# Splits made five rows ahead, the u_a rows moved forward, and the merge bias added by TensorE, in an eight-core hybrid decoder step

## The chip, the cores and the metric

One Trainium2 chip, all 8 NeuronCores of it. One launch runs one program on every core; each core reads a small integer and branches into one of two roles. The metric is the device time in microseconds of the slowest core.

## The reference, cut to what matters

One layer of a decoder trunk over 512 prompt tokens and 64 sampled tokens, model width 2048. The input `x` is multiplied by `w_in` (2048 x 12288), whose columns give `u_a`, `gate_a` (1024 each), `u_b`, `gate_b`, `m_a` and `m_b` (2048 each). Then:

```
pooled diff of u_a -> pool_w -> * pool_scale * silu(gate_a)              = y_a   (T x 1024)
conv of u_b (4 taps) -> r, i = sigmoid(block matmuls) -> a, b -> scan h  (T x 2048)
y_b = h * silu(gate_b)
g_a = sigmoid(m_a + b_merge[0]),  g_b = sigmoid(m_b + b_merge[1])
merged = g_a * (y_a @ w_proj_a) + g_b * (y_b @ w_proj_b)
y = layernorm(alpha * x + merged @ w_out)
```

The recurrence `h` runs over the whole sequence, so a core that owns late tokens has to compute `u_b`, the convolution, the gates and the scan for earlier tokens too. Everything is float32.

## The kernel before, in words

Seven cores are "long" (`r.halves` is true): each owns 64 prompt tokens, and computes `u_b` and its recurrence for 512 token columns. One core (core 7) is "short": it owns 64 prompt tokens and all sampled tokens and has no history. The change concerns both lists in the planner only where `r.halves` is set, so it is a change of the long cores.

**Work units.** The u_b part is 16 channel tiles `n` of 128 channels, each split into 8 ticks; a tick is two 128-deep products, each made of three matmuls of 128x512 on rounded parts (`hi*hi`, `hi*lo`, `lo*hi`; lines 589 to 591). The weights arrive as two blocks of 512 KB for each tile, `("u_b", n, 0)` and `("u_b", n, 1)`, and ahead of its use each block is split: ScalarE copies it into `hi` (line 720), VectorE subtracts into `lo` (line 867). TensorE then waits for `lo`. There are two `hi` buffers.

The other weights are 208 "row" blocks of 512 KB, used as the moving operand: `gate_b`, `u_a`, `gate_a`, `m_a`, `proj_a`, `m_b`, `proj_b`, `out`, in units of 8 blocks (4 for `proj_a`) that make one panel of 512 columns. Except for `u_a`, a row step on a long core is two matmuls whose stationary operand has 64 columns: the even 128-deep slice goes to the lower 64 PSUM partitions and the odd one to the upper 64 (line 648), and the two halves are added afterwards: ScalarE copies the upper half into `low` (line 783), VectorE adds the lower half to it (line 1034). A `u_a` row is two matmuls with 80 stationary columns into the same partitions (line 643). The profile records each of these float32 matmuls as two.

**The order.** The class `Plan` writes one list of steps that all engines follow. For each tile `n` come the 8 u_b ticks, the gates of tile `n-1` after the second tick (lines 601 to 603), then a burst of about 11 row steps (4 ahead of tile 1, 10 ahead of tile 2), and small "turns" (transposes, line 693; the pooling products, line 677) at the end of a u_b tile or, for the first one, after tick 0 of tile 2. Each later task (copy of `u_b` out of PSUM, convolution, tanh of the gates, scan, the sum and the use of a finished unit) is hung behind a step, and each engine executes its tasks in that order, splits included: a split sits ahead of the tasks of its step. The split of `("u_b", n, 0)` stands at tick 4 of tile `n-1`; that of `("u_b", n, 1)` at tick 0 of tile `n`.

**The stream.** SyncE issues all weight blocks in the planner's order. 16 slots hold row blocks and 4 hold u_b blocks, and a load waits until TensorE has used the block that had its slot; 12 more slots open near the end. Small loads (the gate weights, `mean`, `ident`, `pool_w`) are issued by ScalarE in its own order. The merge bias is loaded by SyncE in eight broadcasts of one 512-column row to 64 partitions, and VectorE adds it to the upper half (line 1026), and then the lower half (line 1028).

Of the kernel before, what the change touches and what calls it, by code (L numbers as in the profile page):

```python
# [23 lines left out]
P = 128  # L24
# [48 lines left out]
BETWEEN = [("gate_a", 0, 0), ("gate_a", 1, 0), ("mix", 0, 0), ("gate_b", 1, 0), ("mix", 1, 0), *(("m_a", p, 0) for p in range(PANELS)),  # L73
           ("gate_b", 2, 0), *(("proj_a", p, 0) for p in range(PANELS)), ("m_b", 0, 0), ("gate_b", 3, 0), *(("m_b", p, 0) for p in range(1, PANELS)),
           *(("proj_b", p, 0) for p in range(PANELS))]
LONG_UNITS = [("gate_b", 0, 0), ("gate_b", 1, 0), ("u_a", 0, 0), ("u_a", 1, 0), ("gate_a", 0, 0), ("gate_a", 1, 0), ("mix", 0, 0), ("gate_b", 2, 0), ("mix", 1, 0),
              *(("m_a", p, 0) for p in range(PANELS)), ("gate_b", 3, 0), *(("proj_a", p, 0) for p in range(PANELS)), *(("m_b", p, 0) for p in range(PANELS)),
              *(("proj_b", p, 0) for p in range(PANELS))]
LAST = [("proj_b", p, 1) for p in range(PANELS)] + [("out", p, 0) for p in range(PANELS)]
# [6 lines left out]
RECUR = {"decay_parts": 1, "gated": 1, "less": 2, "root": 4, "decay": 5, "drive": 7, "scan": 7, "y_b": 8}  # L86
OUT_EARLY = 4
ROW_TICK = 0.06
GATES_AT = {(1, 3): 0} | {(n + 1, 1): n for n in range(1, DT - 1)}
WITH_N = {"small_hi": -3, "small_load": -1, "copy_ub": 0, "conv": 0.12, "conv_split": 0.36, "gate_tanh": 2, "decay_parts": 2, "gated": 2, "less": 3, "root": 3,  # L90
          "decay": 4, "drive": 4, "scan": 5, "y_b": 6}
# [15 lines left out]
class Plan:  # L107
# [128 lines left out]
    def ranks(self):  # L236
# [125 lines left out]
def inputs_of(r):  # L362

    s = {"x_rows": (P, PW) if r.halves else (r.tok, D),
         "keep": (P, r.starts), "mean": (r.xo, GROUPS, r.tok)}
    if not r.older:
        s |= {"x_own": (P, DT, r.xo)}
    else:
        s |= {"x": (X_PARTS, P, X_K * r.u)}
    if r.samples:  # L370
        s |= {"conv_hist": (P, DT, r.samples * CH), "h_init": (P, DT, r.samples), "pool_hist": (r.samples * HIST, PW),
              "mean_hist": (r.samples * HIST, GROUPS, r.tok)}
    return s
# [136 lines left out]
def sync_program(sp, nc, r, b, plan, s, io, landed):  # L510

    def x_own(part):
        k = own_tiles(part)
        sp.dma_start(b.x_own[:, k, :], io[r.name + "_x_own"][:, k, :]).then_inc(x_own_landed(s)[part], 16)

    for j, block in enumerate(plan.blocks):
        kind, *which = block
        if j < FIRST_STREAMED:
            continue
        if not r.older and block == ("u_b", 0, 1):  # L520
            for part in range(OWN_PARTS):
                x_own(part)
        if plan.raw[j] == WARM_SLOT and plan.raw_count[j] == 1:
            sp.wait_ge(s.warm, 1)
            sp.wait_ge(s.table_loaded, 1)
        before = plan.raw_before[j]
        if before is not None and plan.blocks[before][0] == "x":
            wait_lo(sp, plan, s, before)
            sp.wait_ge(s.x_kept, plan.blocks[before][1] + 1)
        elif before is not None:  # L530
            sp.wait_ge(s.block_used, plan.done[before])
        raw = raw_block(b, plan, j)
        if kind == "x":
            sp.dma_start(raw, io[r.name + "_x"][which[0]]).then_inc(landed[plan.raw[j]], 16)  # L534
            if which[0] == HEAD_LOADS:
                sp.dma_start(b.params[:, :], io["params"]).then_inc(s.params_landed, 16)
                sp.dma_start(b.small_raw[:, :], io["lru_w"][0]).then_inc(s.small_landed, 16)
                sp.dma_start(b.keep[:, :], io[r.name + "_keep"]).then_inc(s.keep_landed, 16)
        elif kind == "u_b":
            sp.dma_start(raw, io["ub_w"][UB_PARTS * which[0] + which[1]]).then_inc(landed[plan.raw[j]], 16)  # L540
        else:
            sp.dma_start(raw, io["row_w"][row_offset(*which)]).then_inc(landed[plan.raw[j]], 16)  # L542
            kind, p, h = which
            if kind in ("m_a", "m_b") and h == BIAS_WITH:
                m = p + (PANELS if kind == "m_b" else 0)
                if m >= 2:
                    sp.wait_ge(s.row_val, plan.merge_units[m - 2] + 1)
                lanes = slice(OWN, P) if r.halves else slice(0, r.tok)
                sp.dma_start(b.bias[lanes, m % 2, :], io["b_merge"][m].partition_broadcast(lanes.stop - lanes.start)).then_inc(s.bias_landed, 16)
# [12 lines left out]


def tensor_program(pe, nc, r, b, plan, s, ps, landed):
# [29 lines left out]
    def gates(n):  # L594
# [8 lines left out]
            ins = pe.matmul(ps[:, bank, 0:r.xe], lo, b.conv_x_hi[:, :], start=False, stop=True)  # L603
        ins.then_inc(s.gates_done, 1)

    def row(u, kind, p, h):
        j = plan.at["block", "row", kind, p, h]
        blocks = row_blocks(kind, plan.units[u][2])
# [20 lines left out]
        for a in range(2):  # L629
# [73 lines left out]
def scalar_program(act, nc, r, b, plan, s, ps, io, landed):  # L703
# [70 lines left out]
        act.activation(b.root[:, :], b.half[:, :], ACT.Sqrt, scale=0.25).then_inc(s.root_ready, 1)  # L774

    def sum_(u):
        if not r.halves or plan.units[u][0] in ("u_a", "m_a", "m_b"):
            return
        j = plan.at["block", "row", *plan.units[u][:2], row_blocks(plan.units[u][0], plan.units[u][2])[-1]]
        act.wait_ge(s.block_used, plan.done[j])  # L780
# [37 lines left out]
    for i in range(len(plan.behind)):  # L818
# [6 lines left out]
        elif i == plan.at["u_b", 0, UB_TICKS - 1]:  # L825
            act.dma_start(b.mean[:, :, :], io[r.name + "_mean"]).then_inc(s.pool_landed, 16)
            act.dma_start(b.ident[:, :], io["ident"][0:tok, 0:tok]).then_inc(s.ident_landed, 16)
            act.dma_start(b.pool_w[:, :, :, :], io["pool_w"]).then_inc(s.pool_landed, 16)
        for what, *which in plan.behind[i]:
            if what in do:  # L830
                do[what](*which)
# [12 lines left out]
def vector_program(dve, nc, r, b, plan, s, ps):  # L844
# [152 lines left out]
    def sum_(u):  # L997
# [22 lines left out]
        if kind in ("m_a", "m_b"):  # L1020
            m = plan.merge_units.index(u)
            dve.wait_ge(s.bias_landed, 16 * (m + 1))
            dve.wait_ge(s.block_used, plan.done[j])
            if r.halves:
                dve.wait_ge(s.row_val, u)
                dve.tensor_tensor(b.low[0:tok, :], ps[OWN:P, BANK_ROW[u % 2], :], b.bias[OWN:P, m % 2, :], ALU.add).then_inc(s.row_low, 1)
                dve.wait_ge(s.row_low, plan.lows[u])
                dve.tensor_tensor(b.val[0:tok, u % 2, :], src, b.low[0:tok, :], ALU.add).then_inc(s.row_val, 1)
            else:
                dve.tensor_tensor(b.val[0:tok, u % 2, :], src, b.bias[0:tok, m % 2, :], ALU.add).then_inc(s.row_val, 1)  # L1030
            return
        if r.halves:
            dve.wait_ge(s.row_low, plan.lows[u])
# [350 lines left out]
```

## Time and profile before

| | |
|---|---|
| median of 3 runs | 474.91 us (471.47, 474.91, 480.61) |
| the profiled execution, its own time | 474.03 us |
| its slowest core (core 2), span | 472.2 us |
| the other long cores | 465.7 to 472.0 us |
| the short core (core 7) | 451.1 us |
| TensorE busy on core 2 | 427.4 us, 91% |
| VectorE, ScalarE, GpSimd busy | 249.6, 182.7, 35.8 us |
| read from HBM by core 2 | 135.96 MB, 289 GB/s over the span |

The span runs from the first to the last instruction of a core; the device time was 1.8 us over the longest span. All rows below are of core 2, the slowest, unless they name another. The ends of TensorE's matmuls are modelled, so the starts are what to read: from one start to the next is the pace. PEclk 1.00 is the higher of the two clock levels, 2.4 GHz, and 0.50 is 1.2 GHz.

### The profile page before, as it was taken

The page shows a single profiled execution, that of the slowest core. Times are in us where ns is not written, and L with a number is a line of the kernel's source. Part 1 is how long each engine was busy: PE and PEld are TensorE (multiplying, and loading weights), DVE is VectorE, ACT ScalarE, POOL GpSimd, SP SyncE. Part 2 cuts the span into 40 slices and gives each one's busy share as a digit, 9 for nine tenths or more (in the row PEclk, how much of TensorE's full clock was granted, in tenths as well). Part 3 has the DMA queues.
Part 4 walks back from the last instruction along what each step waited for, and adds up shares of the span by engine and source line. Part 5 has one row for each costly group of instructions (what it writes and reads, how often), then busy time and mean ns, then how long its engine had stood idle before and what let it go on. Part 6 is the DMA issues. An engine that isn't in the chain of part 4 may idle for free.

```text
span 472.2 us, 5096 instructions; the slowest of 8 cores (451.1 to 472.2 us)
## 1 busy us (share of the span) xinstructions
PE 427.4 (91%) x1780; PEld 237.4 (50%) x1780; DVE 249.6 (53%) x369; ACT 182.7 (39%) x244; POOL 35.8 (8%) x68
## 2 busy tenths in 40 slices
PE   7779929999999999999999999999999998699950
PEld 3447317356384747473847465655656473123200
DVE  3626374517236455647384665647372946553424
ACT  3612434314243545353345453544536442421100
POOL 1310100000001000001011010100000000000002
PEclk9999978999999999999999999999999999979995
DMA  7999999891986989999999999999999999999922
GB/s 210 324 344 328 309 345 324 229 323 58 285 284 196 316 283 303 273 314 253 315 326 339 340 319 306 344 340 316 330 306 314 295 324 340 342 324 326 339 69 49
DMA packets 40019, 137.01 MB, mean 290 GB/s; under 512 B 4787, under 2 KB 7075, under 8 KB 39730
## 3 DMA queue, kind: packets, MB, share of 16 engines
q1 hardware_dynamic: 37106, 131.82, 86.6%
q10 hardware_dynamic: 2480, 3.11, 2.2%
q0 software_dynamic: 400, 1.67, 1.4%
q8 instruction: 17, 0.28, 0.2%
q14 instruction: 16, 0.13, 0.1%
HBM read 135.96 MB, written 0.62 MB: 289 GB/s over the span
## 4 chain that ended last, share of the span: by engine, by line
PE 74%; DMA 12%; DVE 6%; SPq 3%; ACT 2%; issue 2%; DVEq 0%; ACTq 0%
PE ps L648 28%; PE ps L589 12%; PE ps L590 11%; PE ps L591 11%; PE ps L643 6%; DMA sb_all_raw<-ub_w 5%; DMA sb_long_tail_raw<-row_w 4%; DMA sb_all_raw<-long_x 3%; PE ps L601 2%; PE ps L602 2%; PE ps L603 2%; SPq L542 1%; SPq L534 1%; PE ps L693 1%; DVE sb_long_conv_x L916 1%
## 5 line engine op out<-in xcount | busy, mean ns | idle before, releaser
L589 PE MATMUL ps<-sb_long_x_s,sb_long_hi 128*128 128x512 f32 x256 | 105.1, 410 | 7.8 <-DVE sb_long_x_s L867 5.0
L590 PE MATMUL ps<-sb_long_x_s,sb_long_hi 128*128 128x512 f32 x256 | 102.2, 399 | 0.0
L591 PE MATMUL ps<-sb_long_x_s,sb_long_lo 128*128 128x512 f32 x256 | 102.1, 399 | 0.0
L648 PE MATMUL ps<-sb_all_raw,sb_long_x_own 128*64 128x512 f32 x448 | 100.3, 595 | 0.0
L589 PEld LDWEIGHTS ps<-sb_long_x_s,sb_long_hi 128*128 128x128 f32 x256 | 48.8, 190 | 33.8 <-issue 10.0
L648 PEld LDWEIGHTS ps<-sb_all_raw,sb_long_x_own 128*64 128x64 f32 x448 | 32.4, 137 | 58.8 <-issue 58.4
L867 DVE TENSOR_TENSOR sb_long_lo<-sb_all_raw,sb_long_hi 128x1024 fp32r<-128x1024 f32 x32 | 39.0, 1218 | 30.9 <-ACT sb_long_hi L720 30.8
L591 PEld LDWEIGHTS ps<-sb_long_x_s,sb_long_lo 128*128 128x128 f32 x256 | 48.8, 191 | 11.8
L590 PEld LDWEIGHTS ps<-sb_long_x_s,sb_long_hi 128*128 128x128 f32 x256 | 48.8, 191 | 10.9 <-issue 0.2
L932 DVE SCALAR_TENSOR_TENSOR sb_long_gx<-sb_long_i_tanh,sb_long_conv_x 128x512 f32<-128x512 f32 x16 | 11.1, 692 | 67.9 <-ACT sb_long_i_tanh L762 67.9
L761 ACT ACTIVATE sb_long_r_tanh<-ps,sb_long_bias_ri 128x512 f32<-128x512 f32 x16 | 11.0, 689 | 84.4 <-PE ps L603 79.8
L720 ACT ACTIVATE sb_long_hi<-sb_all_raw 128x1024 fp32r<-128x1024 f32 x32 | 33.5, 1047 | 23.1 <-DMA sb_all_raw<-ub_w 23.1
L1136 POOL TENSOR_TENSOR sb_long_small_lo<-sb_long_small_raw,sb_long_small_hi 128x256 fp32r<-128x256 f32 x16 | 16.3, 1019 | 303.4 <-ACT sb_long_small_hi L736 303.4
L916 DVE SCALAR_TENSOR_TENSOR sb_long_conv_x<-sb_long_conv_ext,sb_long_params,sb_long_conv_x 128x512 f32<-128x512 f32 x48 | 35.9, 748 | 1.4
L783 ACT ACTIVATE sb_long_low<-ps 64x512 f32<-64x512 f32 x22 | 13.0, 593 | 55.9 <-PE ps L648 55.3
L754 ACT ACTIVATE sb_long_conv_x_hi<-sb_long_conv_x 128x512 fp32r<-128x512 f32 x16 | 10.1, 630 | 53.8 <-DVE sb_long_conv_x L916 53.8
L648 PE MATMUL ps<-sb_all_raw,sb_long_yb_s 128*64 128x512 f32 x104 | 24.0, 613 | 4.3 <-DVE sb_long_val L1034 4.3
L643 PE MATMUL ps<-sb_all_raw,sb_long_x_own 128*80 128x512 f32 x64 | 27.9, 593 | 0.0
L744 ACT ACTIVATE sb_long_conv_ext<-ps 128x512 f32<-128x512 f32 x16 | 9.6, 597 | 40.4 <-PE ps L591 26.2
L972 DVE TENSOR_TENSOR_SCAN sb_long_root<-sb_long_decay,sb_long_gx 128x512 f32<-128x512 f32 x16 | 21.6, 1348 | 0.1
L1034 DVE TENSOR_TENSOR sb_long_val<-ps,sb_long_low 64x512 f32<-64x512 f32 x18 | 12.3, 682 | 16.9 <-ACT sb_long_low L783 16.7
L774 ACT ACT_TABLE_LOAD x16 | 20.5, 1283 | 0.3
(106 smaller groups left out, 421.1 us busy)
## 6 DMA issues: line engine op xcount, KB each, us to landing
sb_all_raw<-row_w SPq DMA_DIRECT2D x190, 512.0 KB, 13.4
sb_all_raw<-ub_w SPq DMA_DIRECT2D x32, 512.0 KB, 12.7
sb_long_tail_raw<-row_w SPq DMA_DIRECT2D x18, 512.0 KB, 15.9
sb_all_raw<-long_x SPq DMA_DIRECT2D x8, 512.0 KB, 9.1
sb_long_small_raw<-lru_w ACTq DMA_DIRECT2D x15, 128.0 KB, 6.4
sb_long_pool_w<-pool_w ACTq DMA_DIRECT2D x1, 1024.0 KB, 12.9
sb_long_bias<-b_merge SPq DMA_DIRECT2D x8, 128.0 KB, 11.2
sb_long_tanh_a<-ln_g POOLq DMA_DIRECT2D x1, 512.0 KB, 6.5
```

The costliest lines, as they stand in the source:

```text
L589: pe.matmul(out, hi, b.x_s[:, k, 0:r.u], start=k == 0, stop=False)
L590: pe.matmul(out, hi, b.x_s[:, k, r.u:], start=False, stop=False)
L591: ins = pe.matmul(out, lo, b.x_s[:, k, 0:r.u], start=False, stop=k == DT - 1)
L643: ins = pe.matmul(bank[0:r.xo], b.x_own[:, k, :], w, start=first and a == 0, stop=last and a == 1)
L648: ins = pe.matmul(out, x, w, start=begin, stop=end)
L720: act.activation(dst, src, ACT.Copy).then_inc(s.hi_ready, 1)
L774: act.activation(b.root[:, :], b.half[:, :], ACT.Sqrt, scale=0.25).then_inc(s.root_ready, 1)
L783: act.activation(b.low[to, :], ps[of, BANK_ROW[u % 2], :], ACT.Copy).then_inc(s.row_low, 1)
L867: dve.tensor_tensor(dst, src, f32(hi), ALU.subtract).then_inc(s.dve_lo, 1)
L916: ins = dve.scalar_tensor_tensor(out=b.conv_x[:, :], in0=b.conv_ext[:, k:k + X], scalar=col(CONV_W + k * DT), in1=b.conv_x[:, :], op0=ALU. ...
L972: dve.tensor_tensor_scan(b.root[:, :], b.decay[:, :], b.gx[:, :], 0.0, ALU.mult, ALU.add).then_inc(s.h_ready, 1)
L1136: pool.tensor_tensor(b.small_lo[:, :], b.small_raw[:, :], f32(b.small_hi[:, :]), ALU.subtract).then_inc(s.small_lo, 1)
```

## The change

Four edits, all on the long cores:

1. In `LONG_UNITS` the two `u_a` units go ahead of the second `gate_b` unit.
2. The split of `("u_b", n, 0)`, for `n` from 1, moves from tick 4 of tile `n-1` to the fifth row step from the end of the burst ahead of tile `n` (the first of the burst ahead of tile 1, which has only 4).
3. The eight bias rows are loaded once into 8 partitions, and beside them a table `pick` (8 x 512) of ones and zeros; in each of the eight `m_a` and `m_b` units one more matmul, with 8 contraction rows, 64 stationary columns and 512 moving ones, adds the right bias row to the lower half. It stands between the two matmuls of the unit's first row step. The two loads are issued by ScalarE behind `pool_w`; the eight broadcasts of SyncE, and its waits for the buffer, go.
4. The sum of an `m` unit is then the same as of every other unit: ScalarE copies the upper half, VectorE adds the lower one.

```diff
-LONG_UNITS = [("gate_b", 0, 0), ("gate_b", 1, 0), ("u_a", 0, 0), ("u_a", 1, 0), ("gate_a", 0, 0), ...
+LONG_UNITS = [("gate_b", 0, 0), ("u_a", 0, 0), ("u_a", 1, 0), ("gate_b", 1, 0), ("gate_a", 0, 0), ...
+SPLIT_AHEAD = 5
...
+        if self.r.halves:
+            for n in range(1, DT):
+                burst = [i for i in range(self.at["u_b", n - 1, UB_TICKS - 1], self.at["u_b", n, 0]) if self.steps[i][0] == "row"]
+                made[self.at["block", "u_b", n, 0]] = burst[max(len(burst) - SPLIT_AHEAD, 0)]
...
-            if kind in ("m_a", "m_b") and h == BIAS_WITH:
+            if kind in ("m_a", "m_b") and h == BIAS_WITH and not r.halves:
...
+    def merge_bias(u, kind, p):
+
+        if not r.halves or kind not in ("m_a", "m_b"):
+            return
+        m = p + (PANELS if kind == "m_b" else 0)
+        pe.wait_ge(s.bias_landed, 32)
+        pe.matmul(ps[0:tok, BANK_ROW[u % 2], :], b.bias[0:2 * PANELS, 1, m * tok:(m + 1) * tok], b.bias[0:2 * PANELS, 0, :], start=False, stop=False)
...
             ins = pe.matmul(out, x, w, start=begin, stop=end)
+            if first and a == 0:
+                merge_bias(u, kind, p)
...
-        if not r.halves or plan.units[u][0] in ("u_a", "m_a", "m_b"):
+        if not r.halves or plan.units[u][0] == "u_a":
             return
...
             act.dma_start(b.pool_w[:, :, :, :], io["pool_w"]).then_inc(s.pool_landed, 16)
+            if r.halves:
+                act.dma_start(b.bias[0:2 * PANELS, 0, :], io["b_merge"].rearrange("m o n -> (m o) n")).then_inc(s.bias_landed, 16)
+                act.dma_start(b.bias[0:2 * PANELS, 1, :], io[r.name + "_pick"]).then_inc(s.bias_landed, 16)
...
-            if r.halves:
-                dve.wait_ge(s.row_val, u)
-                dve.tensor_tensor(b.low[0:tok, :], ps[OWN:P, BANK_ROW[u % 2], :], b.bias[OWN:P, m % 2, :], ALU.add).then_inc(s.row_low, 1)
-                dve.wait_ge(s.row_low, plan.lows[u])
-                dve.tensor_tensor(b.val[0:tok, u % 2, :], src, b.low[0:tok, :], ALU.add).then_inc(s.row_val, 1)
```

## Rows read from the trace of the kernel before

**Rows 1.** The page, core 2: busy time, DMA share in 40 slices, row-block loads to landing.
```profile
PE 427.4 (91%) x1780; PEld 237.4 (50%) x1780; DVE 249.6 (53%) x369; ACT 182.7 (39%) x244; POOL 35.8 (8%) x68
...
DMA  7999999891986989999999999999999999999922
...
sb_all_raw<-row_w SPq DMA_DIRECT2D x190, 512.0 KB, 13.4
```

**Rows 2.** Busy time by stretch: engines with instruction counts, PEclk, DMA share, GB/s.
```profile
59.00:69.00 10.00, 0.58 (x4) 0.50 (x4) 7.59 (x12) 3.76 (x5) 0.42 (x1) 0.74 1.00 350
69.00:75.00 6.00, 6.00 (x17) 4.76 (x17) 1.32 (x3) 0.62 (x2) 0.00 (x0) 0.58 1.00 329
...
110.00:120.00 10.00, 10.00 (x39) 5.31 (x38) 8.18 (x13) 3.17 (x6) 1.09 (x3) 1.00 0.26 70
```

**Rows 3.** Timeline of TensorE, 41 to 100 us: start, duration, instruction, idle before.
```profile
41.10 0.50 PE L601 MATMUL ps<-sb_long_conv_x_hi,sb_long_small_hi 128*128 128x512 f32 x1 [0.62 <-DVE sb_long_conv_x_lo L925]
...
48.36 8.80 PE L648 MATMUL ps<-sb_all_raw,sb_long_x_own 128*64 128x512 f32 x40
...
58.37 0.40 PE L591 MATMUL ps<-sb_long_x_s,sb_long_lo 128*128 128x512 f32 x1
68.42 0.66 PE L693 MATMUL ps<-sb_long_ident,sb_long_gate_tok 64*128 64x64 f32 x4 [9.66 <-DVE sb_long_gate_tok L1047]
...
74.18 0.39 PE L589 MATMUL ps<-sb_long_x_s,sb_long_hi 128*128 128x512 f32 x1
...
84.54 15.68 PE L643 MATMUL ps<-sb_all_raw,sb_long_x_own 128*80 128x512 f32 x36
```

**Rows 4.** Timeline of ScalarE and its DMA issues, 30 to 60 us.
```profile
30.62 1.06 ACT L720 ACTIVATE sb_long_hi<-sb_all_raw 128x1024 fp32r<-128x1024 f32 x1 [6.87 <-DMA sb_all_raw<-ub_w]
...
35.43 0.64 ACTq L828 DMA_DIRECT2D sb_long_pool_w<-pool_w  x1
...
54.66 1.06 ACT L720 ACTIVATE sb_long_hi<-sb_all_raw 128x1024 fp32r<-128x1024 f32 x1 [4.14 <-DMA sb_all_raw<-ub_w]
...
58.05 0.60 ACT L744 ACTIVATE sb_long_conv_ext<-ps 128x512 f32<-128x512 f32 x1 [2.03 <-POOL sb_long_small_lo L1136]
```

**Rows 5.** Timeline of VectorE, 55 to 69 us.
```profile
55.75 1.22 DVE L867 TENSOR_TENSOR sb_long_lo<-sb_all_raw,sb_long_hi 128x1024 fp32r<-128x1024 f32 x1 [7.85 <-ACT sb_long_hi L720]
56.90 1.22 DVE L937 SCALAR_TENSOR_TENSOR sb_long_decay<-sb_long_decay,sb_long_half 128x512 f32<-128x512 f32 x1
...
67.59 0.68 DVE L1047 SCALAR_TENSOR_TENSOR sb_long_gate_tok<-sb_long_gate_tok,sb_long_val 64x512 f32<-64x512 f32 x1 [1.25 <-ACT sb_long_gate_tok L802]
```

**Rows 6.** Groups of instructions: count, busy us, mean ns of one, idle before.
```profile
L1026 DVE TENSOR_TENSOR sb_long_low<-ps,sb_long_bias 64x512 f32<-64x512 f32 x8 | 5.5, 693 | 1.6 <-DMA sb_long_bias<-b_merge 1.0 <-PE ps L648 0.4
```

**Rows 7.** Timeline of TensorE, two bursts of 11 rows and what follows.
```profile
164.95 5.37 PE L648 MATMUL ps<-sb_all_raw,sb_long_x_own 128*64 128x512 f32 x24
170.16 1.67 PE L658 MATMUL ps<-sb_long_pool_w,sb_long_diff 128*64 128x256 f32 x7
171.46 0.64 PE L648 MATMUL ps<-sb_all_raw,sb_long_x_own 128*64 128x512 f32 x1
...
176.27 0.50 PE L589 MATMUL ps<-sb_long_x_s,sb_long_hi 128*128 128x512 f32 x1
...
214.18 9.66 PE L648 MATMUL ps<-sb_all_raw,sb_long_x_own 128*64 128x512 f32 x44
223.78 0.50 PE L589 MATMUL ps<-sb_long_x_s,sb_long_hi 128*128 128x512 f32 x1
```

**Rows 8.** Timeline of VectorE near 221 us, inside the second of those bursts.
```profile
220.86 0.69 DVE L925 TENSOR_TENSOR sb_long_conv_x_lo<-sb_long_conv_x,sb_long_conv_x_hi 128x512 fp32r<-128x512 f32 x1 [0.70 <-ACT sb_long_conv_x_hi L754]
```

**Rows 9.** Line 542 (row loads), the eight issued from 42.0 to 52.9 us.
```profile
DMA to landing us min/median/max: 18.4/20.4/21.6
```

**Rows 10.** Line 542, the one load issued at 370.7 us.
```profile
DMA to landing us min/median/max: 4.0/4.0/4.0
```

**Rows 11.** The chain that ended last: start, us, what.
```profile
437.04 18.46 DMA sb_long_tail_raw<-row_w
```

More of the change, by code:

```diff
@@ L75 @@
            *(("proj_b", p, 0) for p in range(PANELS))]
-LONG_UNITS = [("gate_b", 0, 0), ("gate_b", 1, 0), ("u_a", 0, 0), ("u_a", 1, 0), ("gate_a", 0, 0), ("gate_a", 1, 0), ("mix", 0, 0), ("gate_b", 2, 0), ("mix", 1, 0),
+LONG_UNITS = [("gate_b", 0, 0), ("u_a", 0, 0), ("u_a", 1, 0), ("gate_b", 1, 0), ("gate_a", 0, 0), ("gate_a", 1, 0), ("mix", 0, 0), ("gate_b", 2, 0), ("mix", 1, 0),
               *(("m_a", p, 0) for p in range(PANELS)), ("gate_b", 3, 0), *(("proj_a", p, 0) for p in range(PANELS)), *(("m_b", p, 0) for p in range(PANELS)),
@@ L369, in inputs_of @@
         s |= {"x": (X_PARTS, P, X_K * r.u)}
+    if r.halves:
+        s |= {"pick": (8, 8 * r.tok)}
     if r.samples:
@@ L547, in sync_program @@
                     sp.wait_ge(s.row_val, plan.merge_units[m - 2] + 1)
-                lanes = slice(OWN, P) if r.halves else slice(0, r.tok)
-                sp.dma_start(b.bias[lanes, m % 2, :], io["b_merge"][m].partition_broadcast(lanes.stop - lanes.start)).then_inc(s.bias_landed, 16)
+                sp.dma_start(b.bias[0:r.tok, m % 2, :], io["b_merge"][m].partition_broadcast(r.tok)).then_inc(s.bias_landed, 16)
     y = io[r.name + "_y"]
@@ L828, in scalar_program @@
             act.dma_start(b.pool_w[:, :, :, :], io["pool_w"]).then_inc(s.pool_landed, 16)
+            if r.halves:
+                act.dma_start(b.bias[0:2 * PANELS, 0, :], io["b_merge"].rearrange("m o n -> (m o) n")).then_inc(s.bias_landed, 16)
+                act.dma_start(b.bias[0:2 * PANELS, 1, :], io[r.name + "_pick"]).then_inc(s.bias_landed, 16)
         for what, *which in plan.behind[i]:
@@ L1019, in sum_ @@
         src = ps[0:tok, BANK_ROW[u % 2], :]
-        if kind in ("m_a", "m_b"):
+        if kind in ("m_a", "m_b") and not r.halves:
             m = plan.merge_units.index(u)
@@ L1023, in sum_ @@
             dve.wait_ge(s.block_used, plan.done[j])
-            if r.halves:
-                dve.wait_ge(s.row_val, u)
-                dve.tensor_tensor(b.low[0:tok, :], ps[OWN:P, BANK_ROW[u % 2], :], b.bias[OWN:P, m % 2, :], ALU.add).then_inc(s.row_low, 1)
-                dve.wait_ge(s.row_low, plan.lows[u])
-                dve.tensor_tensor(b.val[0:tok, u % 2, :], src, b.low[0:tok, :], ALU.add).then_inc(s.row_val, 1)
-            else:
-                dve.tensor_tensor(b.val[0:tok, u % 2, :], src, b.bias[0:tok, m % 2, :], ALU.add).then_inc(s.row_val, 1)
+            dve.tensor_tensor(b.val[0:tok, u % 2, :], src, b.bias[0:tok, m % 2, :], ALU.add).then_inc(s.row_val, 1)
             return
@@ L1353 @@
             mine |= {"x_own": x}
+        if r.halves:
+            mine |= {"pick": np.repeat(np.eye(8, dtype=f), r.tok, axis=1)}
         if r.samples:
```

## The prediction

> **What bounds the kernel now.** I read the spans of the cores first, then the page, then the timelines of core 2's engines. The short core ends 21 us ahead of the slowest (the table above) and nothing of the change touches it, so it sets nothing unless the long cores gain more than that. TensorE of core 2 is busy 91% of the span [rows 1]. In the middle, from about 75 to 392 us, it runs at one pace: 48 matmuls of u_b and 6 of the gates, each 0.23 to 0.24 us after the one before (30 of them lie from 41.10 to 48.36 [rows 3]), are 12.6 to 13 us, a burst of 11 rows is 9.6 us (214.18 to 223.78 [rows 7]), together some 22.4 us for each tile. There a microsecond on TensorE is a microsecond of the end. VectorE and ScalarE are at 53% and 39% [rows 1] and matter only where TensorE waits for them.
>
> There is one large wait. In tile 2 the turn of the first gate_b unit stands after tick 0. TensorE starts the last matmul of tick 0 at 58.37, then waits 9.66 us for VectorE's gate (line 1047), and comes back at the lower clock: PEclk is 0.74 and 0.58 in the stretches from 59 and 69 us [rows 2], so 1.2 GHz for part of each. Tick 2 starts at 74.18 [rows 3].
>
> Why was the gate late? Follow the queues backwards. VectorE did nothing for 7.85 us until 55.75, and then split the first block of tile 2. The rest of tile 0's recurrence was behind that (line 937 on, from 56.90), then tile 1's convolution, the sum, the gate (67.59) [rows 5]. ScalarE stood at the same split until the block landed, 54.66, with the copy of tile 1's u_b behind it (line 744, 58.05) [rows 4]. Both engines held ready work behind a block that the stream had not brought yet.
>
> The stream is the second bound. Its engines are at 9 or more tenths in nearly all slices [rows 1]; the one deep hole is at 110 to 120 us, 26% [rows 2], when all slots are full. A load takes 13.4 us to landing as a median, queue included [rows 1], but the one issued at 370.7 took 4.0 [rows 10]: there the queue had just run empty. Then the slots of the end open, the queue fills again, and the chain ends on the last load (437.04, for 18.46 us [rows 11]). So the end is TensorE's time at 370 plus a saturated stream of the last 49 blocks.
>
> **The change, part by part.**
>
> *The later split.* Tile 2's first split moves behind the recurrence of tile 0, the copy of tile 1, most of its convolution and the sum of gate_b 0. TensorE ends tile 1 by 48.36 [rows 3], so the copy comes near 48.5, not at 58.05 [rows 4]. The gates of tile 0 are out near 43; tanh, the decay parts and a table load on ScalarE take 4 us, VectorE's rest of the recurrence 3.5 us: scan done near 51, convolution and sum near 54. Then both engines wait for the landing at 54.6, split, and the gate follows after a table load, a tanh and VectorE's 0.68 us: about 59.5 in place of 68.3.
>
> *The u_a rows.* A u_a row costs 1.72 us (36 records in 15.1 us from 84.54 [rows 3], 4 to a row), any other row 0.87 us (9.60 / 11 [rows 7]). Six of them stand in the burst ahead of tile 2 in place of six gate_b rows, so TensorE comes to the turn 5.2 us later, near 63.9. That costs nothing, since the same rows cost it later before. Between gate and turn are then 4 us. What the wait cost: 58.37 to 74.18 are 15.8 us; without it, one matmul of 0.23, a turn of 0.5 (0.66 at the lower clock [rows 3]) and 12 matmuls are 3.5 us. **Gain 12.3 us.** Can the stream follow? The rows used next had been issued by 52.9 and landed within 21.6 us [rows 9], by 74.5; the last of them will be used near 93. Later, the hole at 110 to 120 us [rows 2] takes up the shift. Yes.
>
> *The head.* In ScalarE's order two more DMA issues stand ahead of tile 0's copy, and tile 1's first split stands behind that copy. An issue holds ScalarE 0.64 us (line 828 [rows 4]). Splits of x end at 23.8; after the parameter's exp, the gate weights and GpSimd's part, four issues can start at 27.6 and the copy at 30.0; with two more it starts at 31.3 and ends at 31.9. The split that started at 30.62 [rows 4] starts there, 1.3 us late, and tile 1 with it. Against that tile 0's convolution starts 2.4 us earlier, so the gates' wait of 0.62 us at 41.10 [rows 3] goes. Net **loss 0.5 us**; worst 1.3, best a gain of 0.6.
>
> *The other tiles' splits.* They stand 5 rows, 4.3 us, ahead of use and take 1.05 us on ScalarE and 1.22 on VectorE [rows 4, 5]; this lead is what hides them. The tightest is tile 8: ScalarE's rounded copy of the convolution is out at 220.8 (VectorE takes it up at 220.86 [rows 8]), then hi until 221.9, lo until 223.2, and TensorE needs it at 223.78 [rows 7]. That leaves 0.6 us; no other tile leaves less. Behind such a split wait a unit's sum and use, which have two units of time. Cost 0. If the cover were gone, the lateness would come at up to 13 tiles.
>
> *The bias matmul.* Eight are added: 64 columns wide, 512 long, lower half only. The nearest row is the mix, which also runs in the lower half between row steps: its 4 matmuls of 256 (8 records) lengthen a burst of 11 rows from 9.60 us to 11.32 us (164.95 to 176.27) [rows 7], 1.72 us. The bias is 2 records of 512, so by columns 1.72 x (2 x 512) / (8 x 256) = 0.86 us. The upper half may run ahead beside it (after the mix it did, 171.46 [rows 7]), but the lower half has one matmul more and the next u_b needs the whole array, so nothing comes back. From below: half of it hidden, 0.43; from above: the halves lose their pairing around it, 0.86 for the bias and 0.86 for the partner that no longer runs beside, 1.72. I take 0.86, since the mix has the same place and width. **Loss 8 x 0.86 = 6.9 us**, all of it before 370 us and on the path.
> The Trainium skill, TensorE: Matmul & The Clock Gate, under "Step-by-step: what each phase is for", says that a matmul's throughput is set by the columns streamed alone, which makes 8 contraction rows as dear as 128. No row here has 8; a price by rows would be a sixteenth, 0.4 us for all eight, and the sum would be near the second rival's.
>
> *VectorE, ScalarE, SyncE.* VectorE loses eight adds of 0.69 us [rows 6], ScalarE gets eight copies like line 744's 0.60 [rows 4]. The chain to the value is as long as before, and TensorE needs the bank two units on: 0. SyncE loses eight loads of 128 KB, 3 us of a stream at 340 GB/s, and the waits behind which row loads stood. A row slot is refilled 16 rows, some 32 us, ahead of its next use, and a load takes 13.4 [rows 1], so blocks lie ready some 19 us ahead: 0, and at most 3 us of gain where the stream binds. Both pooling turns now come behind tile 3 and a gate_b turn behind tile 4, as many as before.
>
> *The end.* TensorE comes to 370 us earlier by 12.3 - 0.5 - 6.9 = 4.9 us. The queue was empty there [rows 10], so the load is issued and lands as much earlier, and the tail [rows 11] moves with it.
>
> **The sum.** The profiled execution, 474.03 us with a span of 472.2, becomes 469.1. It stood 0.9 us under the median of the runs, which becomes 474.91 - 4.9 = 470.0 us.
>
> **The rivals.**
>
> *The added matmul breaks the pairing.* It stands between a lower and an upper matmul that run side by side, and its stationary operand has another shape. Against: the upper half's matmul at 171.46 [rows 7] was not held back by the mix in the lower one. Price 1.72 each, 13.8 us: -11.8 + 13.8 is **476.9 us**, slower than before. It decides from 11.8 / 8 = 1.48 us each.
> The Trainium skill, TensorEngine Tiling (Array Packing), under "Key Properties", says that a change of tiling mode drains TensorE. If 8 rows by 64 columns run in another mode than 128 by 64, this rival is what happens; no row shows which mode that shape gets.
>
> *The bias is cheap or absorbed.* It costs 0 to 0.43 us, or the stream's slack on the slowest core takes it up: -11.8 + 0 to 3.4, about **464.8 us**, faster by 2.1%. Against: the empty queue at 370 us [rows 10] leaves core 2 no slack.
>
> *The wait comes back elsewhere.* The late splits miss tile after tile: 0.6 us of margin is thin, and 0.5 us late at 13 tiles is 6.5 us, **476.5 us**. From 4.9 / 13 = 0.38 us late the kernel is no faster. Or the change doesn't do what it says, and the turn in tile 2 still waits; with half of the 12.3 us left, 476.2.
>
> **How the numbers follow.** Forecast 0.62, its own range 467 to 473. Pairing broken 0.13; bias cheap 0.14; the wait elsewhere 0.11. The range takes in most of each rival but not its far side: 464 to 478 us. Faster by over 2% is under 465.4, more than half of the cheap case and a little of the forecast: 0.12. Slower by over 2% is above 484.4 and needs two bad cases at once: 0.04. Within 2%, about what a measurement of this kernel can tell from no change: 0.84.
>
> **What would show it.** TensorE without idle time at the first turn, PEclk 1.00 from 59 to 75 us; the copy of tile 1 near 48.5; a burst with one m unit's first row 10.5 us long, not 9.6; no wait on `lo` in tiles 3 to 15; the chain still ending on loads of the tail. I am wrong if a new wait of TensorE on VectorE or ScalarE appears, if the burst grows by 0.4 or by 1.7 us, or if the end moves by another amount than TensorE's time at 370 us.

## The result and the profile after

The kernel after took 474.74 us as a median of 13 runs (473.81 to 476.45), the kernel before in the same runs 472.81 (471.47 to 480.61). The ratio of after to before is 1.0046, with a 95% interval from 1.003 to 1.0062: the change makes the kernel slower by half a per cent. I had forecast a gain of 4.9 us. In some runs the cores of one die show a lower granted clock and take some per cent longer; the medians include such runs, the ratios leave them out.

The profiled execution of after has spans of 469.4, 472.8, 470.6, 471.3, 472.4, 469.8 and 469.7 us on the long cores. The slowest is core 1 now; core 2 is shown where it is compared with the rows of the kernel before. First the page of the kernel after (core 1): busy time, granted clock and DMA share in 40 slices, row-block loads to landing.

```profile
PE 442.1 (94%) x1796; PEld 240.4 (51%) x1796; DVE 245.2 (52%) x361; ACT 186.7 (39%) x252; POOL 34.5 (7%) x68
...
PEclk9899999999999999999999999999999999879995
DMA  7999999976999996959998999798979899999942
...
sb_all_raw<-row_w SPq DMA_DIRECT2D x190, 512.0 KB, 13.3
```

TensorE is busy 14.7 us longer than in [rows 1] and has 16 instructions more, the two passes of each of eight bias matmuls. VectorE has eight adds less, ScalarE eight copies more. So a wait went and work came. Where this happened is seen at the stretches of [rows 2] on core 2 (us, then busy time and count of PE, PEld, DVE, ACT, POOL, then PEclk, DMA share, GB/s):

```profile
59.00:69.00 10.00, 10.00 (x43) 7.14 (x42) 3.94 (x6) 4.49 (x7) 0.00 (x0) 1.00 1.00 338
69.00:75.00 6.00, 6.00 (x25) 4.22 (x24) 4.38 (x7) 1.97 (x4) 1.37 (x3) 1.00 1.02 352
110.00:120.00 10.00, 10.00 (x47) 5.04 (x44) 4.51 (x5) 4.86 (x6) 0.00 (x0) 1.00 0.99 285
```

The 4 matmuls and PEclk 0.74 of [rows 2] have become 43 and 1.00, and in place of the hole in the stream from 110 to 120 us (DMA share 0.26) the share is 0.99. The turn itself, in the timeline of TensorE on core 2 (answers to 58.37, 68.42 and 74.18 of [rows 3]):

```profile
61.64 0.39 PE L597 MATMUL ps<-sb_long_x_s,sb_long_lo 128*128 128x512 f32 x1
61.97 0.46 PE L709 MATMUL ps<-sb_long_ident,sb_long_gate_tok 64*128 64x64 f32 x4
62.35 0.50 PE L595 MATMUL ps<-sb_long_x_s,sb_long_hi 128*128 128x512 f32 x1
```

No wait is left at it: the gate had been ready for 2.2 us. ScalarE (first) and VectorE (second) of core 2 show why (answers to [rows 4] and [rows 5]):

```profile
29.79 0.60 ACTq L846 DMA_DIRECT2D sb_long_bias<-b_merge  x1
30.42 0.32 ACTq L847 DMA_DIRECT2D sb_long_bias<-long_pick  x1
30.79 0.60 ACT L760 ACTIVATE sb_long_conv_ext<-ps 128x512 f32<-128x512 f32 x1 [4.10 <-PE ps L662]
31.29 1.05 ACT L736 ACTIVATE sb_long_hi<-sb_all_raw 128x1024 fp32r<-128x1024 f32 x1
...
49.20 0.60 ACT L760 ACTIVATE sb_long_conv_ext<-ps 128x512 f32<-128x512 f32 x1 [1.52 <-POOL sb_long_small_lo L1149]
50.22 0.59 ACT L799 ACTIVATE sb_long_low<-ps 64x512 f32<-64x512 f32 x1 [0.42 <-PE ps L662]
55.50 1.06 ACT L736 ACTIVATE sb_long_hi<-sb_all_raw 128x1024 fp32r<-128x1024 f32 x1 [4.68 <-PE ps L657]
```

```profile
49.94 1.22 DVE L991 TENSOR_TENSOR_SCAN sb_long_root<-sb_long_decay,sb_long_gx 128x512 f32<-128x512 f32 x1
...
56.59 1.23 DVE L886 TENSOR_TENSOR sb_long_lo<-sb_all_raw,sb_long_hi 128x1024 fp32r<-128x1024 f32 x1 [2.04 <-ACT sb_long_hi L736]
57.73 0.69 DVE L944 TENSOR_TENSOR sb_long_conv_x_lo<-sb_long_conv_x,sb_long_conv_x_hi 128x512 fp32r<-128x512 f32 x1
59.05 0.68 DVE L1060 SCALAR_TENSOR_TENSOR sb_long_gate_tok<-sb_long_gate_tok,sb_long_val 64x512 f32<-64x512 f32 x1 [0.64 <-ACT sb_long_gate_tok L818]
```

The copy of tile 1 (49.20) and the sum (50.22) are done before ScalarE comes to the split at 55.50; the scan of tile 0 (49.94) is no longer behind it either, and the gate is out at 59.7 in place of 68.3. (The last releaser named at 55.50 is TensorE; the block itself landed at 55.47. Of a wait on several semaphores the profile names one.)

A second gain came at tile 1, where I had counted a wait of 0.62 us and nothing else. The stretch from 33 to 37 us of core 2, before (first) and after (second):

```profile
33.00:37.00 4.00, 3.93 (x10) 3.17 (x11) 0.27 (x2) 0.60 (x1) 0.78 (x2) 0.57 1.02 345
```

```profile
33.00:37.00 4.00, 3.28 (x14) 2.69 (x15) 3.38 (x5) 0.48 (x1) 0.00 (x0) 1.00 0.98 340
```

Before, tile 1 began at 1.2 GHz on this core; after, the granted clock was 1.00. Tile 1 starts 0.65 us later than before and its rows 1.84 us earlier (48.36 [rows 3] becomes 46.52), so its matmuls take 2.5 us less. The other cores show that the clock is only part of this and not a sure one. Before, each of the seven long cores had about 3.4 us at 1.2 GHz somewhere in tile 1's matmuls; after, cores 0, 2 and 5 have none, and cores 1, 3, 4 and 6 still have it (core 3: 0.50 from 34 to 37 us). From first start to last, tile 1's matmuls take 12.5 us on the three and 13.9 to 14.0 on the four, against 14.7 to 16.5 before; the rest of the gain is the wait for the gates.

Then the loss. This is part of a burst of 11 rows with the mix and one m unit's first row, TensorE of core 2, kernel after:

```profile
184.84 1.45 PE L662 MATMUL ps<-sb_all_raw,sb_long_x_own 128*64 128x512 f32 x3
186.22 1.07 PE L618 MATMUL ps<-sb_long_bias 8*64 8x512 f32 x2
187.22 3.65 PE L662 MATMUL ps<-sb_all_raw,sb_long_x_own 128*64 128x512 f32 x14
190.79 0.50 PE L595 MATMUL ps<-sb_long_x_s,sb_long_hi 128*128 128x512 f32 x1
```

This burst began at 177.48, so it lasted 13.31 us; the same burst before was 189.69 to 201.00, 11.31. Usually the passes (the two records of a matmul) of the two halves start in pairs, one pair 0.43 us after the other: 12 of the 14 behind the bias do, and only the last two, at 189.84 and 190.27, stand alone, one half being a matmul behind the other. Around line 618 there are no pairs. Three row passes start at 184.84, 185.27 and 185.70, each alone; nothing starts beside the two passes of the bias (186.22 and 186.70); the next pair starts 1.00 us after the first of these. The weight loads of the same moment (PEld) say the same: between 185.27 and 187.21 only those of the bias start.

```profile
185.27 0.14 PEld L662 LDWEIGHTS ps<-sb_all_raw,sb_long_x_own 128*64 128x64 f32 x1 [0.29 <-issue]
186.22 0.19 PEld L618 LDWEIGHTS ps<-sb_long_bias 8*64 8x64 f32 x2 [0.81 <-issue]
187.21 0.20 PEld L662 LDWEIGHTS ps<-sb_all_raw,sb_long_x_own 128*64 128x64 f32 x4 [0.81 <-issue]
```

Of the eight m units six stand alone in their burst, and each lengthens it by 2.00 us. Tile 11's burst has two, and is 3.14 us longer, not 4.00. Its two visits of the bias look different (answer for core 2, 296 to 310 us):

```profile
297.94 1.02 PE L662 MATMUL ps<-sb_all_raw,sb_long_x_own 128*64 128x512 f32 x2
298.89 1.07 PE L618 MATMUL ps<-sb_long_bias 8*64 8x512 f32 x2
299.89 7.09 PE L662 MATMUL ps<-sb_all_raw,sb_long_x_own 128*64 128x512 f32 x32
306.91 1.07 PE L618 MATMUL ps<-sb_long_bias 8*64 8x512 f32 x2
```

Ahead of the first bias two row passes stand alone, at 297.94 and 298.37. From then on the halves are one matmul out of step, and pairs run right up to the second bias, the last at 306.38. So the second visit adds only 3.14 less 2.00, 1.14 us.

A steady ruler for the whole is the time from the first u_b matmul of tile 5 to that of tile 15: it holds all eight m units and none of the head, and it agrees within 0.1 us on all seven long cores. It is 227.0 us before and 242.1 after: 15.1 us, or 1.89 for each bias matmul on average (six times 2.00 and once 3.14). The gain of the head, measured at the start of tile 5, is 13.1 us as a mean of seven cores (151.5 to 138.4); core by core it lies between 10.8 and 16.0. Together tile 15 starts 2.0 us later, and the kernel is 0.46% of 473, 2.2 us, slower.

### The profile page after: what moved, and what is told of

Its sections match the earlier page's. It is cut to its first block, busy times and chain, and to the rows that moved or that the text cites. A ratio compares the mean times of both kernels' runs of the same rounds, so it can differ in the third digit from the quotient of the medians.

```text
span 472.8 us, 5123 instructions; the slowest of 8 cores (447.6 to 472.8 us)
## 1 busy us (share of the span) xinstructions
PE 442.1 (94%) x1796; PEld 240.4 (51%) x1796; DVE 245.2 (52%) x361; ACT 186.7 (39%) x252; POOL 34.5 (7%) x68
## 4 chain that ended last, share of the span: by engine, by line
PE 82%; DMA 8%; DVE 4%; SPq 2%; issue 1%; ACT 1%; DVEq 0%; ACTq 0%
PE ps L662 31%; PE ps L595 13%; PE ps L596 12%; PE ps L597 12%; PE ps L657 6%; DMA sb_all_raw<-ub_w 4%; DMA sb_long_tail_raw<-row_w 4%; PE ps L618 2%; PE ps L607 2%; PE ps L609 2%; PE ps L608 2%; SPq L541 1%; PE ps L709 1%; SPq L549 1%; DVE sb_long_z L1142 1%
## 5 line engine op out<-in xcount | busy, mean ns | idle before, releaser
L662 PE MATMUL ps<-sb_all_raw,sb_long_x_own 128*64 128x512 f32 x448 | 108.0, 597 | 0.0
L799 ACT ACTIVATE sb_long_low<-ps 64x512 f32<-64x512 f32 x30 | 17.8, 593 | 70.3 <-PE ps L662 69.8
L1149 POOL TENSOR_TENSOR sb_long_small_lo<-sb_long_small_raw,sb_long_small_hi 128x256 fp32r<-128x256 f32 x16 | 14.8, 923 | 300.1 <-ACT sb_long_small_hi L752 300.1
L736 ACT ACTIVATE sb_long_hi<-sb_all_raw 128x1024 fp32r<-128x1024 f32 x32 | 33.3, 1044 | 7.4 <-DMA sb_all_raw<-ub_w 7.2
L1047 DVE TENSOR_TENSOR sb_long_val<-ps,sb_long_low 64x512 f32<-64x512 f32 x26 | 17.7, 681 | 32.6 <-ACT sb_long_low L799 32.5
L962 DVE SCALAR_TENSOR_TENSOR sb_long_root<-sb_long_decay,sb_long_root 128x512 f32<-128x512 f32 x16 | 11.1, 692 | 18.9 <-ACT sb_long_root L790 18.8
```

The costliest lines, as they stand in the source:

```text
L736: act.activation(dst, src, ACT.Copy).then_inc(s.hi_ready, 1)
L799: act.activation(b.low[to, :], ps[of, BANK_ROW[u % 2], :], ACT.Copy).then_inc(s.row_low, 1)
L1149: pool.tensor_tensor(b.small_lo[:, :], b.small_raw[:, :], f32(b.small_hi[:, :]), ALU.subtract).then_inc(s.small_lo, 1)
```

## The experiments

Ten runs, in three groups on one chip each; before took 476.07 us (473.02 to 487.09), 474.31 (472.18 to 526.87) and 474.46 (472.55 to 510.46) there. "Tile 5" and "tile 15" are means of the start of their first u_b matmul over the seven long cores, from the one trace of each kernel.

| kernel | us (median) | ratio to before, 95% | tile 5 | tile 5 to 15 | per m unit |
|---|---|---|---|---|---|
| before | 472.81 | | 151.5 | 227.0 | |
| after | 474.74 | 1.0046 (1.003 to 1.0062) | 138.4 | 242.1 | 1.89 |
| the head alone, second time | 460.75 | 0.9711 (0.9679 to 0.9743) | 138.1 | 227.0 | 0 |
| later splits alone | 463.58 | 0.9781 (0.9738 to 0.9824) | 140.9 | 227.0 | 0 |
| unit order alone | 469.99 | 0.9883 (0.9838 to 0.9927) | 146.3 | 227.0 | 0 |
| 8-row bias alone | 493.45 | 1.0361 (1.0266 to 1.0456) | 151.3 | 242.1 | 1.89 |
| after, 64 rows | 475.42 | 1.0033 (1.0016 to 1.005) | 138.8 | 242.1 | 1.89 |
| after, 128 rows | 469.85 | 0.9897 (0.9833 to 0.996) | 139.5 | 233.8 | 0.85 |
| after, 128 rows, both halves | 464.15 | 0.9788 (0.9756 to 0.982) | 138.0 | 230.4 | 0.43 |
| after, 8 rows, issued twice | 482.49 (lowest of 4) | none | 138.4 | 249.0 | 2.75 |

**The two parts, each alone.** First the head only, with the bias left on VectorE:

```diff
-LONG_UNITS = [("gate_b", 0, 0), ("gate_b", 1, 0), ("u_a", 0, 0), ("u_a", 1, 0), ("gate_a", 0, 0), ...
+LONG_UNITS = [("gate_b", 0, 0), ("u_a", 0, 0), ("u_a", 1, 0), ("gate_b", 1, 0), ("gate_a", 0, 0), ...
+        if self.r.halves:
+            for n in range(1, DT):
+                burst = [i for i in range(self.at["u_b", n - 1, UB_TICKS - 1], self.at["u_b", n, 0]) if self.steps[i][0] == "row"]
+                made[self.at["block", "u_b", n, 0]] = burst[max(len(burst) - SPLIT_AHEAD, 0)]
```

> This kernel has the later splits and the new order, and the merge bias still added by VectorE. Theory A (an eight-row matmul makes TensorE finish what runs and hold back what follows, 1.6 to 2.0 us each, 15 us in all, and that alone ate the gain): TensorE starts tile 15 on core 2 12 to 16 us earlier than before (379.1), and the median falls to 459 to 464 us. Theory B (the head's gain is lost at the end, because the weight stream sets the end): TensorE is as much earlier, but the last loads land within 3 us of before, 452 to 456, and the median stays at 469 to 473. Theory C (by columns, 0.86 us each, 6.9 in all; something else cost 8 us): the median is 466 to 468.

The four runs took 463.32, 464.31, 487.46 and 519.28 us, so no ratio was made. The trace of the first: tile 5 at 138.3, tile 5 to 15 227.0, so 13.2 us gained in the head and none lost later. The same burst as above, here 176.18 to 187.50, lasts 11.32 us as it did before:

```profile
180.54 7.03 PE L653 MATMUL ps<-sb_all_raw,sb_long_x_own 128*64 128x512 f32 x31
187.50 0.50 PE L594 MATMUL ps<-sb_long_x_s,sb_long_hi 128*128 128x512 f32 x1
```

It ran once more:

> The kernel before with the later splits and the new order of the units, bias by VectorE, a second time and with more rounds, since too few undisturbed runs were left for a ratio. Theory A (the head alone is the whole gain of the change, and the first bias form takes it back): 463 to 464 us, a ratio near 0.978 to 0.98. Rival B: the two low runs of the first time were luck, 466 to 468 us.

460.75 us (458.47 to 461.61, 6 runs), ratio 0.9711. Better than I expected of it: from tile 15 to the last matmul no core took more than 76.2 us, where in the first run's trace cores 4 and 5 took 79.7 and 79.6. Those two had a granted clock of 0.77 from 395 to 440 us, against 0.92 on cores 0 and 3. Tile 5 and tile 15 agree within 0.2 us, so the difference is at the end alone. Theory A had 463 to 464 us; B is out.

Then the bias only, with the old head; its edit is the bias part of the diff of the change.

> Splits and order as before, and only the merge bias moved to TensorE with eight rows. Theory A: TensorE starts tile 15 15 us later than before, median 482 to 489 us (up to 3 us can be hidden by the stream's slack at the end). Theory C: 6.9 us later, median 476 to 480 us. Theory B: TensorE later, but the end within 3 us of before, 473 to 476 us.

493.45 us, ratio 1.0361, and 242.1 us from tile 5 to tile 15. Tile 15 starts 14.9 us later, as A had it, but the median is 4 us above A's 482 to 489: the lowest run took 487.62 and the traced one 489.26. The 15.1 us come with the bias matmul alone, with or without the new head. The two parts add up on TensorE: -13.2 + 14.9 is 1.7 us, where the whole change has 2.0.

**Why 1.89 and not 0.86.** Three kernels change the bias matmul alone: its rows twice, its number once. With 128 rows, of which 120 are zeros:

```diff
-        pe.matmul(ps[0:tok, BANK_ROW[u % 2], :], b.bias[0:2 * PANELS, 1, m * tok:(m + 1) * tok], b.bias[0:2 * PANELS, 0, :], start=False, stop=False)
+        pe.matmul(ps[0:tok, BANK_ROW[u % 2], :], b.bias[:, 1, m * tok:(m + 1) * tok], b.bias[:, 0, :], start=False, stop=False)
```

> The changed kernel, with the bias rows and the table of ones padded by zeros to 128 partitions, so that the added matmul has the same shape as its neighbours (128 rows by 64 columns). Output and number of matmuls are the same, the two loads are 256 KB each instead of 16 KB. Theory A: the step with the bias costs 0.86 us more, not 1.6 to 2.0; 8 us less than the changed kernel on TensorE, median 466 to 469 us. Theory C (the shape does not matter): as the changed kernel, 474 to 476 us.

469.85 us, ratio 0.9897; 233.8 us from tile 5 to 15, 0.85 for each unit. Place, columns and count are those of after; the rows differ and are sixteen times as many, and the two loads grow with them. Its burst, timeline of TensorE on core 2:

```profile
188.52 0.59 PE L618 MATMUL ps<-sb_long_bias 128*64 128x512 f32 x1
188.58 0.59 PE L662 MATMUL ps<-sb_all_raw,sb_long_x_own 128*64 128x512 f32 x1
188.95 0.59 PE L618 MATMUL ps<-sb_long_bias 128*64 128x512 f32 x1
189.00 3.11 PE L662 MATMUL ps<-sb_all_raw,sb_long_x_own 128*64 128x512 f32 x11
192.05 0.50 PE L595 MATMUL ps<-sb_long_x_s,sb_long_hi 128*128 128x512 f32 x1
```

Now a row pass of the upper half starts 0.06 us behind each bias pass. With 64 rows (the same edit with `0:64`):

> The kernel after, with both operands of the bias matmul padded with zeros to 64 rows. With 128 rows the matmul cost 0.86 us each, with 8 rows 1.9. Theory A (any number of rows that fits into half of the array's 128 or less puts the matmul into another shape than the row matmuls around it, and the change of shape is what costs): 64 rows cost as much as 8, from tile 5 to tile 15 core 3 takes 242 us and the time is that of the kernel after, about 475 us. Rival B (only the smallest shapes are dear, as 8 rows fit into 32): 64 rows cost 0.86 each as 128 did, 234 us from tile 5 to tile 15, and about 469.5 us.

475.42 us, ratio 1.0033, 242.1 us: as dear as 8 rows, and with the same picture of one lone pair of passes:

```profile
183.57 3.17 PE L662 MATMUL ps<-sb_all_raw,sb_long_x_own 128*64 128x512 f32 x11
186.66 1.07 PE L618 MATMUL ps<-sb_long_bias 64*64 64x512 f32 x2
187.66 3.65 PE L662 MATMUL ps<-sb_all_raw,sb_long_x_own 128*64 128x512 f32 x14
```

So it is not that 8 rows are few; both 8 and 64 rows differ from the 128 x 64 of the row matmuls, and both are dear. Is each such matmul slow, or the visit to the shape?

```diff
-        pe.matmul(ps[0:tok, BANK_ROW[u % 2], :], ...)
+        for _ in range(2):
+            pe.matmul(ps[0:tok, BANK_ROW[u % 2], :], ...)
```

> The kernel after, with the eight-row matmul issued twice in a row and the picking rows halved, so that the same bias comes out. It separates what the entry into and the exit from the eight-row shape cost from what its columns cost. Theory A (what lies around the shape is drained and held back once for each visit, the matmul itself runs at its columns): the second of a pair adds 0.86 to 1.0 us, eight of them 6.9 to 8 us; from tile 5 to tile 15 core 3 takes 249 to 250 us in place of 242.1, and the time is about 481 us. Rival B (every eight-row matmul is slow by itself, 1.9 us wherever it stands): 257 us from tile 5 to tile 15, and about 489 us. Rival C (the whole cost is entry and exit, the second is hidden): 242 to 244 us, and the time of the kernel after.

249.0 us from tile 5 to 15 on each core: the second of a pair adds 6.9 / 8 = 0.86 us, its bare columns. Two of its runs took 482.49 and 484.66 us, near the 481 expected, and two 506. Four passes in a row:

```profile
187.69 1.93 PE L619 MATMUL ps<-sb_long_bias 8*64 8x512 f32 x4
189.55 3.65 PE L663 MATMUL ps<-sb_all_raw,sb_long_x_own 128*64 128x512 f32 x14
```

1.86 us from the first of them to the next row pass, where one pair took 1.00. A visit therefore costs 1.03 us on average (1.89 less 0.86) however long it is. The starts divide it. Where passes usually start 0.43 us apart, the one into the bias comes after 0.52, the next after 0.48, the row pass behind after 0.52 and its next after 0.48: 0.28 us at the edges. That leaves 0.86 of the 1.14 us by which a visit alone in its burst exceeds its columns (2.00 less 0.86), one partner that no longer runs beside. The bias stands between a lower and an upper matmul of one row, so the lower one has run alone and the upper one comes behind. Tile 11's second visit bears this out: the halves are out of step already, no pass stands alone, and it costs 1.14 us, columns and edges only. No run put the eight-row bias behind both halves of a row, which would test it directly.

**A cheaper form.** 128 rows, and 256 columns to each half, side by side. It stands behind both halves of the row now, so two things differ from the kernel with 128 rows:

```diff
+        for a in range(2):
+            cols = slice(a * PANEL // 2, (a + 1) * PANEL // 2)
+            pe.matmul(ps[OWN * a:OWN * (a + 1), BANK_ROW[u % 2], cols], b.bias[:, 1, m * tok:(m + 1) * tok], b.bias[:, 0, cols], start=False, stop=False)
...
-            if first and a == 0:
+            if first and a == 1:
```

> As the kernel with 128 rows, but the bias goes half to the lower and half to the upper partitions, columns 0 to 255 in one matmul and 256 to 511 in the other, side by side. Theory A: 0.43 us for each unit, 3.4 in all, median 463 to 467 us, some 3 us under the kernel with 128 rows. If two neighbouring matmuls of 256 columns do not run side by side, it is equal to that kernel.

464.74 us, ratio 0.978 (0.9717 to 0.9843), 230.4 us from tile 5 to 15: 0.43 for each unit, half the columns, one form of 0.38 us for each of the passes:

```profile
L620 PE MATMUL ps<-sb_long_bias x32: 379/379/379, 163.6 to 342.5; 128*64 128x256 f32 x32
```

Beside the kernel with the head alone, in the same group:

> The kernel after with the bias matmul padded to 128 rows and split, 256 columns to each half of the array, beside the kernel with the head's edits alone. It costs TensorE 0.45 us for each of eight units, 3.6 us, and saves VectorE eight adds and the stream eight loads. Theory A (only TensorE's time counts in the middle, and part of the 3.6 us is taken up by the slack of the tail): 0 to 3.6 us above the kernel with the head alone, most likely 1 us. Rival B (the eight loads fewer pay for the matmuls in the saturated tail): 1 us or more below it.

464.15 us (463.16 at the lowest), ratio 0.9788, against 460.75 for the head alone: 3.4 us more, and TensorE's 230.4 less 227.0 is 3.4. It is the upper end of what A allowed, not the 1 us that it held most likely; the saved adds and loads gave nothing that can be seen, and B is out.

**The head, part by part.** The later splits only:

> The kernel before, with the first split of each u_b tile moved to five rows ahead of its end, the old order of the units and the bias still added by VectorE. Theory A (the long wait at the turn of tile 2 came from the split that stood on a load not yet there; both engines had ready work behind it): the gate is out near 59.5 us in place of 68.3, TensorE comes to the turn near 58.6, so at most some 1 us of the wait of 9.7 us is left; tile 5 starts 11 to 13 us earlier than in the kernel before, and the time is 461 to 465 us, within 1 us of the kernel with both head edits. Rival B (the reordered rows are needed as well, as the gate comes later than 59.5): 3 to 5 us of the wait stay, tile 5 starts 8 to 10 us earlier, about 466 to 468 us.

463.58 us, ratio 0.9781, as A had it; tile 5 starts 10.6 us earlier than before. What is left of the wait, TensorE of core 2:

```profile
58.73 0.50 PE L594 MATMUL ps<-sb_long_x_s,sb_long_hi 128*128 128x512 f32 x1 [1.65 <-DVE sb_long_lo L872]
...
60.74 0.43 PE L698 MATMUL ps<-sb_long_ident,sb_long_gate_tok 64*128 64x64 f32 x4 [0.35 <-DVE sb_long_gate_tok L1052]
```

At the turn only 0.35 us are left, but a wait of 1.65 us has come at tile 2's first matmul, which now waits for the split of a block that landed at 56.34. I had not named that wait: TensorE ends the ten gate_b rows before the block has landed and is split. Six of the seven long cores have it, one has not. The order only:

> The kernel before, with only the two u_a units put ahead of the second gate_b unit: 6 rows of 1.72 us stand in the burst ahead of tile 2 in place of 6 of 0.87 us. Theory A (it moves 5.2 us of TensorE's work ahead of a wait whose end is fixed by the landing of tile 2's first block): the wait of 9.7 us shrinks to some 4.5 us, tile 5 starts 5 us earlier, and the time is about 470 us. Rival B (the order is what removes the wait, through the banks or the sum): the wait is gone, and the time is 461 to 465 us. Rival C (the order changes which loads stand ahead of that block, and the block lands later): no gain, 473 to 476 us.

469.99 us, ratio 0.9883; tile 5 starts 5.2 us earlier, as much as six u_a rows take more than six gate_b rows. The wait stays, shorter:

```profile
68.98 0.66 PE L693 MATMUL ps<-sb_long_ident,sb_long_gate_tok 64*128 64x64 f32 x4 [4.27 <-DVE sb_long_gate_tok L1047]
```

The gate is out at about the time of [rows 5]; TensorE only comes later to it. Together the two give 13.2 to 13.4 us: the split gives 10.6, and the order some 2.7 more, by covering the landing of tile 2's block; with both edits no matmul of a long core from tile 1 to tile 5 starts more than 0.8 us after the one before it.

## Why the prediction was wrong

**What bounds the kernel, and the wait in tile 2**: right. The stretch behaved as its queues said: copy at 49.20 (forecast 48.5; GpSimd held it), scan near 51, gate out at 59.7 (59.5). TensorE came to the turn at 61.97, not 63.9, because tile 1 was faster. From the start of tile 1 to that of tile 5 core 2 took 119.1 us before and 104.2 after, 14.9 less; tile 1's matmuls are 2.5 of them, so the wait gave 12.4 where I had 12.3. But core 2 had one of the longest waits: the matmul at the turn started 10.05 us after the one before it there and 7.3 to 7.6 on cores 0, 3 and 5. As a mean of seven cores the wait gave 10.9 us.

**The head**: I had a loss of 0.5 us, and it was a gain. The later start is 0.65 us on core 2 (I had 1.3) and not seen in the mean: tile 1 starts at 33.4 us before and 33.3 after. Its matmuls take 2.5 us less on core 2 and 2.2 us less on average. I read only core 2's 0.62 us in front of the gates; on cores 0, 3 and 5 that wait was over 2 us. I also missed the stretch at 1.2 GHz, PEclk 0.57 from 33 to 37 us. It was gone on three cores of seven, where it is worth 1.5 us (14.0 less 12.5); why on these three stays open. So the net is 13.1 us on average and not 11.8: 2.2 from tile 1 and 10.9 from the wait. That it comes so near is in part luck, as my two terms were off in opposite directions.

**The other tiles' splits**: right, at no cost. With the late splits in it the ruler still reads 227.0 us on every core; the margin of 0.6 us at tile 8 held.

**The bias matmul**: this is the step that failed. I took 0.86 us, "since the mix has the same place and width". It cost 1.89 us on average, 15.1 in place of 6.9 us, and outside my upper bound of 1.72. Columns and place were right: the run with 128 rows measured 0.85. But the mix has 128 contraction rows, and the row I reasoned from could say nothing of 8. The difference that I noted under the rival, "its stationary operand has another shape", was the one that counted. The 8.2 us missed here, less the 1.3 that the head gave more, are the 6.9 us between a forecast of -4.9 and TensorE's +2.0.

**The rival "the added matmul breaks the pairing"** is what happened, by its mechanism: the partner no longer runs beside. I gave it 0.13 on the strength of one row, the upper half running on after the mix (171.46 [rows 7]), which was again 128 rows beside 128 rows. Its price of 1.72 lacked 0.28 us of edges where a visit is alone in its burst (2.00), and had a partner too many at tile 11's second (1.14); its time of 476.9 us was nearer than mine. The Trainium skill, TensorEngine Tiling (Array Packing), under "Key Properties", says that changing the tiling mode, not just the tile, drains TensorE; the traces agree with such a cost, with 1.89 us for 8 and for 64 rows and 0.85 for 128. The Trainium skill, TensorEngine Tiling (Array Packing), under "Tiling Modes", lists 64 rows by 64 columns and 32 by 64 apart from 128 by 64. The runs fit that if 64 rows go by the first and 8 by one of the two; no trace names the mode, so that the mode is what changed is argued and not shown. What the runs show is the price by rows.

The Trainium skill, TensorE: Matmul & The Clock Gate, under "Step-by-step: what each phase is for", sets the price by the columns alone. Here that holds inside a shape: 0.85 for 512 columns and 0.43 for 256, and 0.86 for the second eight-row matmul of two. Between shapes the measured price is higher: 1.03 us on top belong to the visit, and by columns alone my sum came out at 6.9 us.

**"The bias is cheap or absorbed"**: no; 3.4 us of columns in the cheapest form came out as 3.4 us. **"The wait comes back elsewhere"**: no, except in the half of the change with the splits alone, at tile 2's first matmul.

**VectorE, ScalarE, SyncE**: right, 0. **The end**: the chain still ends on the last load (answer to [rows 11], on core 1):

```profile
438.90 17.32 DMA sb_long_tail_raw<-row_w
```

From tile 15 to the last matmul the seven cores take 72.9 to 77.0 us before, 73.8 to 74.9 after, 72.9 to 76.2 with the head alone the second time. So the end moves with TensorE to within 2 us, and which core is last changes from run to run. The kernels without the eight bias loads show 74.2 to 75.1 on average, those with them 74.9 to 76.5 (the 76.5 is the first trace of the head alone, with the cores 4 and 5 named above). Whether the loads make that difference no run settles.

## What to carry over

Before a small matmul is put between matmuls that run side by side in parts of the array, compare all three sizes with theirs, contraction rows too: padding with zeros to the same number of rows made it cost less than half here. When a sum has a gain and a loss of like size, the price that came from a neighbouring row decides the sign, so look at what that neighbour has in common with the new work and what not. And time the parts of a bundled change one by one: the head alone makes this kernel 2.9% faster (0.9711), and the bias on TensorE, in the four forms tried, gives part of that back (128 rows) or all of it (8 and 64 rows), as VectorE had the time for its adds.

## What the runs showed of the hardware

- A matmul of 8x64 or 64x64 among matmuls of 128x64 ran with nothing beside it: 1.00 us from its first pass to the next row pass, 2.00 us in all where it was alone in its burst, 1.14 more for a second in the same burst, and 1.89 on average. Padded to 128x64 it cost 0.85 us. A second one directly behind added 0.86.
- Matmuls of 256 columns on both halves side by side, 128 rows each, cost 0.43 us for the pair.
- A stretch of some 3.4 us at 1.2 GHz in tile 1 was there on all seven long cores before and on four of them after, and cost about 1.5 us where it was.
- The pace of TensorE in the middle of the kernel repeats to 0.1 us over seven cores and from run to run, while the whole time varies by 2 us and more at the end; a price of half a microsecond can be read from that pace and not from the total.
